# A new timetable for gather picks and dense work in a two-layer trunk

### What does this kernel compute?

```python
for l in range(DEPTH):                                   # 2
    xn = rms_norm(h, norm_mix_g[l])
    q, k, v, z_gmlp, g_a, g_b = split(xn @ w_in[l])
    attn = sliding_window_attention(rope(q), rope(k), v, attn_sinks[l])
    spat = gmlp_spatial_gating(z_gmlp, ...)
    merged = sigmoid(g_a) * (attn @ w_attn_branch[l]) + sigmoid(g_b) * (spat @ w_gmlp_branch[l])
    h = h + merged @ w_out[l]
    h = h + peer(rms_norm(h, norm_ffn_g[l]), ...)
return rms_norm(h, final_norm_g)

def peer(xn, w_query, sub_keys, u_tab, v_tab):
    # 8 heads: top 16 of two times 128 sub-key scores, then top 16 of the 256 sums
    # -> expert ids (B, S, 8*16) and softmax gates
    u = take(u_tab, ids); hid = gelu(einsum('td,tkd->tk', x, u))
    v = take(v_tab, ids); return einsum('tk,tkd->td', gates * hid, v)
```

### What does the change do?

Positions in the streams of the four engines are moved; the dense pieces, the picks and their arithmetic are the same. `gmlp_branch` and `attn_branch` have their transposes split off. `ACC_AT` goes from 3 (the sum of a block is added to `h` at pick 3 of the next block) to `PICKS - 1` (at the last pick of its own). Routing parts 2 and 3 of steps 1 to 3 run at two picks a step instead of one. ScalarE's stream is moved in the same way as the two shown.

```diff
-ACC_AT = 3
+ACC_AT = PICKS - 1
...
@@ -490,15 +490,19 @@
                         last = pe.matmul(bank(n_bank + j), lhs[:, k, :], w[:, k, :], start=(k == 0), stop=(k == 3))
                     last.then_inc(w_used, 1)
 
-            def gmlp_branch(d):
+            def spat_transposes(d):
                 pe.wait_ge(spat_ready, d + 1)
                 transposes(1, [spat[:, t * P:(t + 1) * P] for t in range(4)], branchT_ps)
+
+            def gmlp_branch(d):
                 pe.wait_ge(branchT_ready, 2 * d + 1)
                 branch(d, W_GMLP, spatT, gmlp_bank(d))
 
-            def attn_branch(d):
+            def attn_transposes(d):
                 pe.wait_ge(attn_ready, d + 1)
                 transposes(0, [attn[:, 2 * t:2 * t + 2, :].rearrange("p h d -> p (h d)") for t in range(4)], branchT_ps)
+
+            def attn_branch(d):
                 pe.wait_ge(branchT_ready, 2 * d + 2)
                 branch(d, W_ATTN, attnT, 4)
 
...
@@ -597,54 +603,62 @@
             v_picks(0, 24, 35)
             for e in range(STEPS - 1):
                 d = e + 1
-                if e > 0:
+                if e == 0:
+                    v_picks(0, 35, 44)
+                else:
                     v_picks(e, 0, 8)
                     xm_transposes(d)
                     v_picks(e, 8, 9)
                     project_in(d, (Q,))
-                    v_picks(e, 9, 12)
+                    v_picks(e, 9, 13)
                     project_in(d, (KV,))
-                    v_picks(e, 12, 14)
+                    v_picks(e, 13, 15)
                     project_in(d, (ZU,))
-                    v_picks(e, 14, 17)
+                    v_picks(e, 15, 20)
                     project_in(d, (ZV,))
-                    v_picks(e, 17, 20)
+                    v_picks(e, 20, 24)
+                    project_in(d, (GA0,))
+                    v_picks(e, 24, 28)
                     qk_transposes(d)
-                    project_in(d, (GA0,))
-                    v_picks(e, 20, 25)
                     project_in(d, (GA1,))
-                    v_picks(e, 25, 28)
+                    v_picks(e, 28, 34)
                     project_in(d, (GB0,))
-                    v_picks(e, 28, 32)
+                    v_picks(e, 34, 39)
                     project_in(d, (GB1,))
-                    v_picks(e, 32, 35)
+                    v_picks(e, 39, 44)
                 scores(d)
-                v_picks(e, 35, 37)
+                v_picks(e, 44, 48)
                 spatial(d)
-                v_picks(e, 37, 43)
+                v_picks(e, 48, 54)
                 probs_transposes(d)
-                v_picks(e, 43, 45)
+                v_picks(e, 54, 56)
                 probs_values(d)
+                spat_transposes(d)
+                v_picks(e, 56, 58)
                 gmlp_branch(d)
-                v_picks(e, 45, 49)
+                v_picks(e, 58, 61)
+                attn_transposes(d)
+                v_picks(e, 61, 62)
                 attn_branch(d)
-                v_picks(e, 49, 54)
+                v_picks(e, 62, 67)
                 project_out(d)
-                v_picks(e, 54, 66)
+                v_picks(e, 67, 75)
                 xf_transposes(d)
+                v_picks(e, 75, 76)
                 query(d, 0)
-                v_picks(e, 66, 70)
+                v_picks(e, 76, 79)
                 sides(d, 0)
                 query(d, 1)
-                v_picks(e, 70, 75)
+                v_picks(e, 79, 85)
                 sides(d, 1)
+                v_picks(e, 85, 88)
                 query(d, 2)
-                v_picks(e, 75, 79)
+                v_picks(e, 88, 92)
                 query(d, 3)
-                v_picks(e, 79, 83)
+                v_picks(e, 92, 97)
                 sides(d, 2)
                 sides(d, 3)
-                v_picks(e, 83, PICKS)
+                v_picks(e, 97, PICKS)
             v_picks(STEPS - 1, 0, PICKS)
             v_picks(STEPS, 0, LAG)
 
...
                 hb = h[e % BLOCKS]
-                v_settled(min((e + 1) * PICKS + ACC_AT - BEHIND, TOTAL))
+                v_settled(e * PICKS + ACC_AT - BEHIND)
                 vec.wait_ge(vpe_used, pe_picks((e + 1) * PICKS))
...
@@ -1220,59 +1242,59 @@
             picks(0, 33, 36)
             for e in range(STEPS - 1):
                 d, b = e + 1, (e + 1) % BLOCKS
-                if e > 0:
-                    picks(e, 0, ACC_AT)
-                    take_acc(e - 1)
-                    picks(e, ACC_AT, LAG)
+                if e == 0:
+                    picks(0, 36, 48)
+                else:
+                    picks(e, 0, BEHIND)
                     v_settled(e * PICKS)
                     norm_begin(h[b], xf[b])
-                    picks(e, LAG, 6)
+                    picks(e, BEHIND, 4)
                     vec.wait_ge(mix_in, 16 * 2)
                     norm_end(h[b], xf[b], gain_mix, xm_ready)
-                    picks(e, 6, 7)
-                    route_among(e, 2, e, 7, 1)
-                    picks(e, 16, 18)
+                    picks(e, 4, 6)
+                    route_among(e, 2, e, 6, 2)
                     rope(d)
-                    picks(e, 18, 19)
-                    route_among(e, 3, e, 19, 1)
-                    picks(e, 28, 30)
+                    picks(e, 24, 25)
                     layer_norm_begin(d)
-                    picks(e, 30, 33)
+                    picks(e, 25, 28)
                     layer_norm_end(d)
-                    picks(e, 33, 36)
+                    route_among(e, 3, e, 28, 2)
+                    picks(e, 46, 48)
                 softmax_args(d)
-                picks(e, 36, 41)
+                picks(e, 48, 52)
                 spatial_gate(d)
-                picks(e, 41, 46)
+                picks(e, 52, 58)
                 attention_out(d)
-                picks(e, 46, 52)
+                picks(e, 58, 64)
                 merge(d)
-                picks(e, 52, 62)
+                picks(e, 64, 70)
                 add_mixer(d)
-                picks(e, 62, 65)
+                picks(e, 70, 72)
                 ffn_norm_end(d)
-                picks(e, 65, 74)
-                route_among(d, 0, e, 74, 2)
-                picks(e, 92, 95)
-                route_among(d, 1, e, 95, 2)
-                picks(e, 113, PICKS)
+                picks(e, 72, 80)
+                route_among(d, 0, e, 80, 2)
+                picks(e, 98, 99)
+                route_among(d, 1, e, 99, 2)
+                picks(e, 117, ACC_AT)
+                take_acc(e)
+                picks(e, ACC_AT, PICKS)
 
 
             e = STEPS - 1
-            picks(e, 0, ACC_AT)
-            take_acc(e - 1)
-            picks(e, ACC_AT, 8)
-            route_among(e, 2, e, 8, 1)
-            picks(e, 17, 20)
-            route_among(e, 3, e, 20, 1)
-            picks(e, 29, 64)
+            picks(e, 0, 6)
+            route_among(e, 2, e, 6, 2)
+            picks(e, 24, 28)
+            route_among(e, 3, e, 28, 2)
+            picks(e, 46, 64)
             norm_begin(h[0], xf[0])
             picks(e, 64, 66)
             vec.wait_ge(mix_in, 16 * 3)
             norm_end(h[0], xf[0], gain_mix, y_ready)
-            picks(e, 66, PICKS)
+            picks(e, 66, ACC_AT)
+            take_acc(e)
+            picks(e, ACC_AT, PICKS)
             picks(STEPS, 0, BEHIND)
-            take_acc(e)
+            v_settled(TOTAL)
             norm_begin(h[1], xf[1])
             norm_end(h[1], xf[1], gain_mix, y_ready)
```

More of the change, by code:

```diff
@@ L574, in _ @@
             project_in(1, (KV,))
+            spat_transposes(0)
             gmlp_branch(0)
+            attn_transposes(0)
             attn_branch(0)
@@ L839, in _ @@
                 d = e + 1
-                if e > 0:
-                    gelus(e, 0, 4)
+                if e == 0:
+                    gelus(0, 32, 48)
+                else:
+                    gelus(e, 0, 2)
                     root()
-                    gelus(e, 4, 8)
+                    gelus(e, 2, 6)
                     take_xm(d)
+                    gelus(e, 6, 10)
                     take_q(d)
-                    gelus(e, 8, 12)
+                    gelus(e, 10, 14)
+                    take_kv(d)
+                    gelus(e, 14, 16)
+                    take_z(d, ZU)
+                    gelus(e, 16, 18)
@@ L847, in _ @@
                     gate_exps(e, 2)
[L848 to L851, removed]
+                    gelus(e, 18, 22)
                     take_z(d, ZV)
+                    gelus(e, 22, 26)
+                    root()
+                    take_gates(d, (GA0,))
+                    gelus(e, 26, 28)
                     take_qkT(d)
-                    gelus(e, 20, 24)
-                    take_gates(d, (GA0,))
@@ L856, in _ @@
-                    gate_exps(e, 3)
[L857 to L862, removed]
+                    gelus(e, 28, 32)
+                    take_gates(d, (GA1,))
+                    gelus(e, 32, 36)
+                    take_gates(d, (GB0,))
```

(41 more changed lines are left out.)

### What did one profiled run look like?

The page is one execution under the profiler, slowest core; times in us unless marked ns, Lnnn a source line. Parts: engine busy times, 40 slices in busy tenths (PEclk is TensorE's granted clock), DMA queues, the critical chain, the costliest instruction groups (busy, mean ns, idle before and its releaser), DMA issues.

```text
span 1726.8 us, 13014 instructions
## 1 busy us (share of the span) xinstructions
PE 1310.9 (76%) x3828; PEld 652.9 (38%) x3828; DVE 1152.1 (67%) x2442; ACT 494.1 (29%) x1435; POOL 602.6 (35%) x523
## 2 busy tenths in 40 slices
PE   7998866879767499796967588987886655767664
PEld 3548322437422243343722143443752222222221
DVE  2215699644787867745589786764498789766566
ACT  2301443321233223412233232442232322223222
POOL 0001233332444422322344523233244543554542
PEclk9999888998888799898988789899898878888987
DMA  9886998998999999999999999999899999999996
GB/s 347 284 321 248 362 420 341 384 420 351 417 420 420 420 392 419 420 421 368 414 419 420 420 384 419 420 407 421 356 404 420 420 420 399 382 419 421 420 420 281
DMA packets 96566, 676.03 MB, mean 391 GB/s; under 512 B 12528, under 2 KB 12528, under 8 KB 15344
## 3 DMA queue, kind: packets, MB, share of 16 engines
q0 software_dynamic: 73728, 536.90, 75.6%
q1 hardware_dynamic: 22768, 138.30, 20.7%
HBM read 674.12 MB, written 1.05 MB: 391 GB/s over the span
## 4 chain that ended last, share of the span: by engine, by line
PE 35%; DMA 32%; DVE 20%; issue 6%; ACT 3%; POOL 3%; SPq 0%; POOLq 0%; DVEq 0%
DMA uv_ring<-in_peer_uv,ids 32%; PE ps L404 13%; PE ps L555 10%; DVE uv_ring L1158 7%; PE ps L530 6%; DVE h L1170 4%; PE ps L490 3%; POOL uv_ring L382 3%; PE ps L410 1%; ACT L769 1%; DVE pair_i L1058 1%; DVE pair_i L1061 1%; PE ps L540 1%; DVE pair_s L1060 1%; DVE pair_s L1057 1%
## 5 line engine op out<-in xcount | busy, mean ns | idle before, releaser
L555 PE MATMUL ps<-uv_ring,diag 128*128 128x512 f32 x1488 | 791.9, 684 | 317.6 <-ACT diag L783 277.2
L382 POOL DMA_INDIRECT uv_ring<-in_peer_uv,ids x512 | 601.1, 1174 | 1097.3 <-PE ps L555 702.8
L1158 DVE SCALAR_TENSOR_TENSOR uv_ring<-xf,uv_ring 128x1024 f32<-128x1024 f32 x512 | 623.0, 1225 | 387.5 <-DMA uv_ring<-in_peer_uv,ids 379.5
L555 PEld LDWEIGHTS ps<-uv_ring,diag 128*128 128x128 f32 x1488 | 309.8, 217 | 769.4 <-ACT diag L783 386.8
L769 ACT ACTIVATE acts<-dots 128x2 f32<-128x2 f32 x256 | 52.0, 203 | 856.1 <-DVE uv_ring L1158 855.8
L404 PE MATMUL ps<-w_ring,xT 128*128 128x512 f32 (+1 forms) x608 | 261.9, 587 | 15.5 <-ACT xT L668 10.7
L1170 DVE SCALAR_TENSOR_TENSOR h<-uv_ring,coef,h 128x1024 f32<-128x1024 f32 x140 | 179.3, 1281 | 41.7 <-ACT coef L773 41.4
L404 PEld LDWEIGHTS ps<-w_ring,xT 128*128 128x128 f32 x608 | 118.1, 196 | 152.7 <-issue 132.9
L783 ACT ACTIVATE diag<-ident,coef 128x128 f32<-128x128 f32 x372 | 137.7, 397 | 89.2 <-PE ps L555 81.6
L530 PE MATMUL ps<-xT,w_ring 128*128 128x128 f32 x1024 | 125.7, 287 | 4.5 <-ACT xT L743 4.5
L530 PEld LDWEIGHTS ps<-xT,w_ring 128*128 128x128 f32 x1024 | 124.2, 203 | 7.5 <-ACT xT L743 6.1
(11 more groups left out here) (134 smaller groups left out, 647.5 us busy)
## 6 DMA issues: line engine op xcount, KB each, us to landing
w_ring<-in_w_halves SPq DMA_DIRECT2D x116, 1024.0 KB, 8.7
uv_ring<-in_peer_uv,ids POOLq DMA_INDIRECT x512, 13.8
w_ring<-in_w_halves SPq DMA_DIRECT2D x8, 512.0 KB, 11.1
uv_ring<-in_w_halves SPq DMA_DIRECT2D x4, 1024.0 KB, 8.4
keysT<-in_keys_t SPq DMA_DIRECT2D x2, 1024.0 KB, 11.4
h<-in_x SPq DMA_DIRECT2D x2, 512.0 KB, 7.5
gain_mix<-in_norm_mix_g SPq DMA_DIRECT2D x2, 512.0 KB, 9.6
gain_ffn<-in_norm_ffn_g SPq DMA_DIRECT2D x2, 512.0 KB, 20.2
```

The source lines that it names most:

```text
L382: pool.indirect_dma_start(out=uv_ring[:, n % RING, :, :].rearrange("p t d -> p (t d)"), out_offset=None, in_=peer_uv, in_offset=bass.Indir ...
L555: mm = pe.matmul(acc[:, j * BANK:(j + 1) * BANK], diag[:, i % DIAGS, :], uv_ring[:, n % RING, 1, j * BANK:(j + 1) * BANK], start=(c == 1), ...
L1158: vec.scalar_tensor_tensor(out=row, in0=xf[n // PICKS % BLOCKS][:, :], scalar=1.0, in1=row, op0=ALU.mult, op1=ALU.mult, accum_out=dots[:, ...
```

### How fast was the old version?

| what | value |
|---|---|
| time, median of 3 runs | 1730.19 us (1730.07 to 1730.94) |
| profiled execution, its time | 1728.62 us |
| profiled execution, span | 1726.8 us |
| TensorE busy | 1310.9 us, 76% |
| DVE busy | 1152.1 us, 67% |
| ScalarE busy | 494.1 us, 29% |
| bytes moved by DMA | 676.03 MB, mean 391 GB/s |
| gathers, share of the DMA engines' span | 75.6% |
| weights and other direct loads, share | 20.7% |
| chain of waits, shares | PE 35%, DMA 32%, DVE 20%, issue 6% |

### What happened to the run time?

The edit hardly moved the run time (-0.38%).

The changed kernel takes 1722.74 us (median of 20 runs, 1716.72 to 1731.37), the one before 1729.72 us (20 runs, 1726.66 to 1732.20). The ratio is 0.9962, 95% interval 0.9954 to 0.9971, so the gain is 6.6 us: it is real, and about a quarter of the 25 us forecast. The profiled execution of the changed kernel has a span of 1717.7 us, 9.1 us under that of before; at 1719.48 us it was one of the fastest of the 20, so the traces show some 2 us more gain than the medians.

A forecast was written before the change was run, and what follows sets the result against it. The prediction took DMA engines to bound most of the 1730 us; gains of 12 + 3 + 5 + 4 + 1.3 = 25 us gave 1705 us, 8 times in 10 between 1692 and 1723, faster 0.84.

The forecast's parts named there:

- DMA is the limit: Most of the span: DMA engines bound it; the change moves no bytes, so it wins only what slow stretches lack under 420 GB/s.
- Query stages: At 380 to 440, 800 to 840 and 1200 to 1280 us, lacking 21.6 us: new transpose and query slots win 12.
- Block starts: At 1000 to 1040 us and the slice of the start before it, lacking 3.8 and 2.9 us: earlier sum and norm give 3.
- Last routing at two picks a step: Last block, 1440 to 1500 us, lacking 6.0 us with DVE busy 52.6 of 60: at two picks DVE fits, winning 5.
- First mixed stretch: At 260 to 340 us, lacking 11.8 us, more than half kept by the unchanged routing before it: 4 us won.
- The sum leaves the tail: Kernel's end: the sum into h, an add of 1.3 us, leaves the tail and saves 1.3 us.
- The way to the other side: Picks 56 to 97: TensorE and ScalarE wait on each other, the ring drains in three stretches, 8 us each: 1742 us; slower 0.09.

### Why was the prediction right in part and wrong in its size?

The forecast was 1705 us, 25 us under before; measured were 1722.74 us, 6.6 under, at the upper end of the range given (1692 to 1723). **The main cause of the missing gain is the place of three of ScalarE's copies in its stream.** With the copies of the transposed probabilities, merged branches and feed-forward input moved two to four picks earlier and nothing else touched, the changed kernel takes 1702.69 us, 20.0 us less (18.5 by the ratios to the kernel before). The copy of the probabilities alone is worth 8.1 us. And the kernel before takes 1748.13 us, 18 to 19 us more, when only that copy is moved later.

How it works: TensorE's sum of pick n frees a ring buffer. A copy that stands behind the gelu of pick m on ScalarE cannot run before pick m has landed and DVE has taken its product. For the attention values m is 53, and TensorE had only summed up to pick 50 when it needed the copy. It stood idle for 3.3 us with picks already landed behind it in its own stream. The engine's clock then added to it: in the 8 us from 341 the granted clock is 0.54, close to the lower of its two levels, 1.2 GHz, and the 32 matmuls of the attention values take 6.92 us; with the copy early they take 3.68 us, at 1.00. The Trainium skill, "TensorE: Matmul & The Clock Gate", section "What's actually happening", says that activity of the engine releases the throttle and idle time brings back half rate; the trace agrees, 0.54 after two idle stretches of 4.4 and 3.3 us. For 12.4 us no gather was issued.

ScalarE's stream is not in the diff printed ahead, and there it can be seen:

```diff
-                gelus(e, 36, 40)
+                gelus(e, 48, 54)
                 take_probsT(d)
-                gelus(e, 40, 44)
+                gelus(e, 54, 56)
                 take_spatT(d)
...
-                gelus(e, 48, 52)
+                gelus(e, 60, 66)
                 take_mergedT(d)
...
-                gelus(e, 60, 64)
+                gelus(e, 70, 74)
                 take_xfT(d)
```

It was not moved like the other streams: the copies came closer to TensorE's use of them. The table has the pick at which each stands on ScalarE, the pick at which TensorE needs it, and TensorE's longest wait for it.

| copy | before | changed | three copies earlier |
|---|---|---|---|
| probabilities | 40, 45, no wait | 54, 56, 3.3 us | 50, 56, no wait |
| merged branches | 52, 54, 1.1 us | 66, 67, 5.5 us | 64, 67, 1.1 us |
| input of the queries | 64, 66, 1.1 us | 74, 75, 6.1 us | 72, 75, 1.1 us |

With the copy of the probabilities at 44 in the kernel before, one pick ahead of its use, the wait is 5.7 us. Where TensorE waits 1.1 us for the last two, that is about the copy's own length (1.00 us). Two picks apart cost 1.1 us in two places and 3.3 us in a third, behind the softmax: the distance warns, and the wait in the trace decides.

Point by point:

- *DMA is the limit, only what the slow windows lack can be won.* Right. Over six kernels what was lacking between 260 and 1500 us moved with the span, within 3.5 us: 48.4 us before, 35.8 after the change (span 9.1 shorter), 28.9 with one copy early (17.2 shorter), 18.0 with three (27.9 shorter), 69.2 in the kernel before with the copy of the probabilities late (22.1 longer), 42.6 in the kernel before with the new last routing alone (2.3 shorter).
- *Query stages, 12 us.* 22.0 us were lacking in the stretches 380 to 460, 760 to 1000 and 1200 to 1440, and 12.7 are after the change: 9.3 us. A little less than forecast; with the three copies earlier the same stretches lack 7.9, which is 14.1 won.
- *Block starts, 3 us.* About 6.3 (7.2 lacking in 460 to 760 and 1000 to 1140, 0.9 after). Undersized. Sum, norm and routing were all moved there, and no run separates them.
- *Last routing at two picks a step, 5 us.* The stretch fills, 6.0 us to nothing, but put alone into the kernel before it gives 3.1 us (1.6 to 4.7).
- *First mixed stretch, 4 us won.* **This is the step that failed.** In the forecast's own window, 260 to 340, 4.4 us were won (11.8 to 7.4 lacking), but 7.5 us were lost in the 20 us right behind it, which had been full, so the stretch to 380 lost 3.2 (11.9 to 15.1). The same stage in step 3, nearly full before and not in the sum at all, lost 5.8 (1.3 to 7.1). The two together lost 9.0 us where 4 were to be won, 13.0 apart, and that is as much as lies between the 25 us forecast and the 12.6 us by which the lack fell in all. The forecast looked for losses in the trace of before and asked what the new slots do there; it put at nothing what they could cost in the stages that were full. Of the 12.6 us, 9.1 show in the span of the profiled execution and 6.6 in the medians.
- *The sum leaves the tail, 1.3 us.* Wrong: from the last gather to the store it is 24.0 us before and 24.1 after. The add was moved ahead of the last product on DVE, which then starts 15.0 us after the last gather is issued instead of 13.5; DVE works through add, product and last sums one after the other there in either order.
- *The way to the other side: TensorE and ScalarE wait in order on each other between picks 56 and 97.* That mechanism is the one that ate the gain, beginning at picks 50 to 56 rather than behind them. It was priced at 8 us in each of three stages, beside half of the gain, and 1705 stood on its not happening at all. Instead it took part of the gain: 7.5 and 7.1 us lacking in the two wide attention stages, and waits of up to 6.1 us at the query stages.

What stays open: why only 3.1 of the 6.0 us filled by the new last routing alone show in the time, beyond the fit given by bytes moved after the last gather; which of the two later copies gives how much of the 11.9 us that they bring together; and the larger spread of the changed kernel (14.7 us between its runs, 5.5 before).

### What carries over to other kernels?

When several engines run in-order streams through one ring of buffers, a slot is judged by two numbers: the item that the producer of a piece has to have passed, and the item up to which its consumer has freed buffers when it needs it. Put a copy between engines right behind what it depends on, as early as the stream allows, even if the engine waits a little there, and leave the slack between copy and use. Here ScalarE came to wait 11.3 and 11.7 us for two sets of transposes, and the kernel was faster for it. And when slots are moved, go over the stages that were full as well as those that were not, and take a filled hole for a gain only after the next stage and the tail have been seen.

### What did the runs show of the hardware?

- One idle wait of 3.3 us ahead of 32 short matmuls cost as much again in their own duration: 6.92 against 3.68 us, at a granted clock of 0.54 in that stretch. Without that wait the clock was 0.74 behind the 4.4 us wait shortly before and 1.00 again for the matmuls. In the kernel before, with the copy of the probabilities moved late, a wait of 2.38 us did the same, some 12 us behind one of 5.86: 7.02 us, at 0.50 from 320 to 328. So these waits of TensorE were paid twice.
- Gathers of 8 KB rows alone hold 420 GB/s for a stretch of 200 us (1500 us to the last gather, kernel before), and gathers with weight loads do so too (600 to 740 us in the changed kernel, where the gathers take 72% of the DMA engines' span and the other loads 29%). The Trainium skill, "DMA: Bandwidth & Descriptors", section "Specifications", gives some 358 GB/s as the HBM limit of one core, the 716 of a stack divided by its two cores, and 435 as that of the fabric; here, with one core at work and 674.12 MB read from HBM, the measurement is above the first and under the second, and decides.
